# Last down projection by token rows: tokens stationary, 512 weight columns streaming, 32 sampled tokens in fp32 column strips

### What is the reference?

```python
def _swiglu(x, w_gate, w_up, w_down):
    return (jax.nn.silu(x @ w_gate) * (x @ w_up)) @ w_down
...
    x = x + 0.5 * _swiglu(_rmsnorm(x, lw['g_ffn1']), lw['w1_gate'], lw['w1_up'], lw['w1_down'])
...
    x = x + y
    x = x + 0.5 * _swiglu(_rmsnorm(x, lw['g_ffn2']), lw['w2_gate'], lw['w2_up'], lw['w2_down'])
    return x, k_a, v_a, logf_a, conv_new, C, n, m
```

### What does the change do?

The second down projection now has a block of 128 tokens of `hid` stationary and streams 512 weight columns: for a k-tile and half, two token blocks by two column ranges by three fp32r matmuls. The 32 sampled tokens are multiplied in plain fp32 with `hid_sample` (128 x 32) stationary and the raw weights streaming, 256 columns for each of four strips of 32 output partitions, two k-tiles in a burst between the fp32r ones. A raw slot is loaded again only after its strips. `X` is transposed to token rows during `down1a`, copied to `y_rows` and `y_strips`, and VectorE adds the products to these; there is no separate transposition at the end. PSUM use is five banks for products and three for transposes. The narrow groups `down1c` are gone; halves of 1024 columns are kept to the end.

```diff
@@ -90,8 +91,7 @@
     mixer = [("in_a", 4, KD, KD, plain[:6]), ("in_m", 3, KD, KD, plain),
              ("in_o", 2, KD, KD, plain[:4]),
              ("out_a", 1, H, H, plain[:6]), ("out_b", 2, H, H, plain[:5]), ("out_m", 2, H, H, plain)]
-    ending = swiglu[:-1] + [("down{}b", 1, 20, 20, plain), ("down{}c", 2, 20, 20, plain[:4])]
-    for n, part in ((0, swiglu), (0, mixer), (1, ending)):
+    for n, part in ((0, swiglu), (0, mixer), (1, swiglu)):
         for name, count, nk, real, tiles in part:
             out[name.format(n)] = Group(turn, index, nk, real, tiles)
...
@@ -290,9 +290,10 @@
             n0T = l_("n0T", [P, NB * H])
     right_side.close()
     mem.append(swiglu_memory(1))
-    scope, l_ = area("left")
+    scope, r_ = area("right")
     with scope:
-        y_rows = l_("y_rows", [P, 3, D])
+        y_rows, y_strips = r_("y_rows", [P, 2, D]), r_("y_strips", [P, 2, QW])
+        hid_sample = r_("hid_sample", [P, CHUNK, SM])
     block = ctx.enter_context(nc.Block())
...
+    def y_sample_part(half, q):
+        c = half * UW + q * QW
+        return O["y_sample"].rearrange("b t d -> (b t) d")[:, c:c + QW], y_strips[q * SM:(q + 1) * SM, half, :]
+    D1A, D1B = groups["down1a"], groups["down1b"]
...
+        def load_down(g, k0, down):
+            for half in range(2):
+                for kt in range(g.turns):
+                    for pair in range(2):
+                        step = half * 2 * g.turns + 2 * kt + pair
+                        if step >= 2:
+                            sp.wait_ge(sem("raw_used"), strips_used(g, 0) + step - 1)
+                        src = lambda s: down(k0, half * UW)(min(kt * SLOTS + s, g.real - 1))
+                        load_turn(g.turn + half * g.turns + kt, (2 * pair, 2 * pair + 1), src)
...
-        for u in (9, 11):
-            sp.wait_ge(sem("y_rows_ready_v"), u // 2 + 1)
-            sp.dma_start(*y_part(u % 3, 3, 4)).then_inc(sem("y_stored"), 16)
+        sp.wait_ge(banks_free, freed(D1B, 1, 1))
+        for q in range(4):
+            sp.dma_start(*y_sample_part(1, q)).then_inc(sem("y_stored"), 16)
+        for t in range(2):
+            for q in (2, 3):
+                sp.wait_ge(banks_free, freed(D1B, 1, 2 + 2 * t + q - 2 if t + q < 4 else NBANK))
+                sp.dma_start(*y_part(t, q, q + 1)).then_inc(sem("y_stored"), 16)
...
@@ -1361,6 +1386,9 @@
                         dve.wait_ge(sem("silu_ready"), i * 4 + (t0 + j + 1))
                         nc.vector.tensor_tensor(up[:, j, :], up[:, j, :], gate[:, j, :], ALU.mult).then_inc(
                             sem("hid_made"), 1)
+                    for j in range(nj if n == 1 else 0):
+                        dve.wait_ge(sem("hid_made"), i * 4 + (t0 + j + 1))
+                        nc.vector.tensor_copy(hid_sample[:, i * 4 + (f0 + j), :], up[:, j, TP:T])
                     for j in range(nj):
                         dve.wait_ge(sem("hid_made"), i * 4 + (t0 + j + 1))
                         nc.vector.tensor_scalar(hid_hi[:, i * 4 + (f0 + j), :], up[:, j, :], 1.0, None,
...
+                    turn_page(13)
+                if (n, part) == (1, "a"):
+                    for half in range(2):
+                        for kt in range(D1A.turns):
+                            step = 2 * (half * D1A.turns + kt)
+                            x_rows_copy(step)
+                            split_pair(D1A.turn + step // 2 + 1, 0, UW)
+                            x_rows_copy(step + 1)
+                            if kt == D1A.turns - 1:
+                                dve.wait_ge(sem("x_rows_copied"), 4 + 4 * half)
+                                dve.wait_ge(sem("x_rows_copied_v"), 4)
+                                rows_add(D1A, half)
+                            split_pair(D1A.turn + step // 2 + 1, 2, UW)
             d = groups[f"down{n}b"]
             if n == 0:
...
-                split_pair(d.turn + d.turns, 2, groups["down1c"].width)
+                with dve.Fori(1, d.turns) as kt:
+                    for s in range(SLOTS):
+                        split_lo(d.turn + kt, s, UW)
+                split_pair(d.turn + d.turns, 0, UW)
+                rows_add(d, 0)
+                split_pair(d.turn + d.turns, 2, UW)
+                with dve.Fori(1, d.turns) as kt:
+                    for s in range(SLOTS):
+                        split_lo(d.turn + d.turns + kt, s, UW)
+                rows_add(d, 1)
...
+        def x_rows_copy(u):
+            q, t = u // 3, u % 3
+            if u < 12 and t == 2:
+                dve.wait_ge(sem("x_rows_done"), u + 1)
+                for j in range(2):
+                    r = (q % 2 * 2 + j) * SM
+                    ins = nc.vector.tensor_copy(y_strips[r:r + SM, q // 2, :], ps[0:SM, 7, j * QW:(j + 1) * QW])
+                ins.then_inc(sem("x_rows_copied_v"), 1)
+        def rows_add(g, half):
+            turn, gi = g.turn + half * g.turns, g.index + half
+            dve.wait_ge(sem("raw_used"), strips_used(g, half + 1))
+            y = y_strips[:, half, :]
+            nc.vector.scalar_tensor_tensor(y, ps[:, 0, 0:QW], 0.5, y, ALU.mult, ALU.add).then_inc(banks_free, 1)
+            for b in range(4):
+                if b < 3:
+                    dve.wait_ge(bank_done, gi * (NBANK - 1) + (1 + b if b < 2 else NBANK - 1))
+                else:
+                    dve.wait_ge(w_used, (turn + g.turns) * 2 + 2)
+                c = half * UW + b % 2 * 512
+                y = y_rows[:, b // 2, c:c + 512]
+                nc.vector.scalar_tensor_tensor(y, ps[:, 1 + b, :], 0.5, y, ALU.mult, ALU.add).then_inc(
+                    banks_free, 1 if b < 3 else 4)
         def short_half(g, half, scale):
...
-        def down_add(g, i, tile):
-            n = len(g.tiles)
-            for b in range(n):
-                wait_bank(dve, g, g.turn + i * g.turns, g.index + i, b)
-                x = X[:, tile + b, :]
-                nc.vector.scalar_tensor_tensor(x, ps[:, b, 0:T], 0.5, x, ALU.mult, ALU.add).then_inc(
-                    banks_free, 1 if b < n - 1 else NBANK + 1 - n)
-        g = groups["down1c"]
...
-            groups_products(groups[f"down{n}a"], 2, *hid, (hr, 43 * n))
+            if n == 0:
+                groups_products(groups[f"down{n}a"], 2, *hid, (hr, 0))
+            else:
+                for half in range(2):
+                    for kt in range(D1A.turns):
+                        row_products(D1A, half, kt, *hid, (hr, 43), x_to_rows)
...
+                groups_products(groups[f"down{n}b"], 2, *hid, (hr, CHUNK))
+            else:
+                for half in range(2):
+                    for kt in range(D1B.turns):
+                        row_products(D1B, half, kt, *hid, (hr, 43 + CHUNK))
...
+        def x_to_rows(half, step, b):
+            u = half * 2 * D1A.turns + step
+            if u >= 12 or b != 3:
+                return
+            q, t = u // 3, u % 3
+            pe.wait_ge(banks_free, D1A.index * NBANK + NBANK)
+            if q >= 1:
+                pe.wait_ge(sem("x_rows_copied" if t < 2 else "x_rows_copied_v"), 2 * q - 1 + t if t < 2 else q)
+            for j in range(4):
+                n = TT[t][1]
+                ins = tr(ps[0:n, 5 + t, j * P:(j + 1) * P], X[:, q * 4 + j, t * P:t * P + n], ident[:, :])
+            ins.then_inc(sem("x_rows_done"), 1)
+        def strip_products(g, half, step, hid_ready):
+            kt, pair = step // 2, step % 2
+            turn = g.turn + half * g.turns + kt
+            slots = [s for s in (2 * pair, 2 * pair + 1) if kt * SLOTS + s < g.real]
+            pe.wait_ge(hid_ready[0], hid_ready[1] + kt * SLOTS + slots[-1] + 1)
+            for s in slots:
+                k = kt * SLOTS + s
+                pe.wait_ge(w_loaded[s], turn * 32 + 32)
+                for q in range(4):
+                    ins = mm(ps[q * SM:(q + 1) * SM, 0, 0:QW], hid_sample[:, k, :], w_raw[:, s, q * QW:(q + 1) * QW],
+                             start=k == 0, stop=k == g.real - 1, skip_group_check=True)
+            ins.then_inc(sem("raw_used"), 1)
+        def row_products(g, half, kt, hid_hi, hid_lo, hid_ready, between=None):
+            turn, gi = g.turn + half * g.turns + kt, g.index + half
+            for pair in range(2):
+                slots = [s for s in (2 * pair, 2 * pair + 1) if kt * SLOTS + s < g.real]
+                step = 2 * kt + pair
+                if step == 0:
+                    pe.wait_ge(banks_free, gi * NBANK + 1)
+                    strip_products(g, half, 0, hid_ready)
+                pe.wait_ge(w_lo_ready, turn * SLOTS + (2 * pair + 2))
+                pe.wait_ge(hid_ready[0], hid_ready[1] + kt * SLOTS + slots[-1] + 1)
+                for b in range(1, 5):
+                    if step == 0:
+                        pe.wait_ge(banks_free, gi * NBANK + (b + 1))
+                    r, c = (b - 1) // 2 * P, (b - 1) % 2 * 512
+                    for s in slots:
+                        k = kt * SLOTS + s
```

(120 more changed lines are left out.)

### Where does the old version spend its time?

The page is one execution under the profiler, slowest core; times in us unless marked ns, Lnnn a source line. Parts: engine busy times, 40 slices in busy tenths (PEclk is TensorE's granted clock), DMA queues, the critical chain, the costliest instruction groups (busy, mean ns, idle before and its releaser), DMA issues.

```text
span 2281.1 us, 47658 instructions
## 1 busy us (share of the span) xinstructions
PE 2254.9 (99%) x17510; PEld 2219.2 (97%) x17510; DVE 1236.4 (54%) x1941; ACT 836.7 (37%) x1118; POOL 130.7 (6%) x177
## 2 busy tenths in 40 slices
PE   9999999999999999998999999999999999999998
PEld 8999999999999999997999889999999999999998
DVE  6555554345555456466576676655444434554443
ACT  4333333333333344443343433533333333333332
POOL 3311110000000001000001001000000000000000
PEclk9999999999999999999999999999999999999999
DMA  7877764665555544557454656555554545555444
GB/s 204 225 209 202 202 204 166 184 196 165 165 161 178 174 154 158 181 188 283 148 169 126 194 145 184 158 169 164 167 165 166 177 166 172 166 165 166 166 132 151
DMA packets 188222, 399.90 MB, mean 175 GB/s; under 512 B 21244, under 2 KB 46964, under 8 KB 188128
## 3 DMA queue, kind: packets, MB, share of 16 engines
q1 hardware_dynamic: 179504, 376.25, 52.4%
q0 software_dynamic: 8256, 21.77, 3.6%
q10 hardware_dynamic: 368, 0.60, 0.1%
HBM read 380.43 MB, written 18.09 MB: 175 GB/s over the span
## 4 chain that ended last, share of the span: by engine, by line
PE 93%; DVE 4%; DMA 2%; ACT 1%; issue 1%; SPq 0%; ACTq 0%; DVEq 0%
PE ps L2051 29%; PE ps L2053 29%; PE ps L2052 29%; DVE w_lo L1135 1%; DMA w_raw<-in_w_up 1%; ACT w_hi L724 0%; PE ps L2075 0%; PE ps L2135 0%; DMA x_rows<-in_x_sample 0%; DVE rsx L1172 0%; PE ps L2651 0%; PE ps L2136 0%; ACT Sm L947 0%; PE ps L2555 0%; PE ps L2525 0%
## 5 line engine op out<-in xcount | busy, mean ns | idle before, releaser
L1135 DVE TENSOR_TENSOR w_lo<-w_raw,w_hi 128x1024 fp32r<-128x1024 f32 (+3 forms) x732 | 792.8, 1123 | 942.1 <-ACT w_hi L724 941.1
L724 ACT CAST w_hi<-w_raw 128x1024 fp32r<-128x1024 f32 (+3 forms) x732 | 674.6, 968 | 1275.5 <-PE ps L2053 1250.3
L2051 PE MATMUL ps<-x_hi,w_hi 128*128 128x288 f32 (+1 forms) x2752 | 814.3, 296 | 5.5 <-DVE w_lo L1135 3.3
L2053 PE MATMUL ps<-x_hi,w_lo 128*128 128x288 f32 (+1 forms) x2752 | 815.0, 296 | 0.0
L2052 PE MATMUL ps<-x_lo,w_hi 128*128 128x288 f32 (+1 forms) x2752 | 808.9, 294 | 0.0
L2051 PEld LDWEIGHTS ps<-x_hi,w_hi 128*128 128x128 f32 x2752 | 518.9, 189 | 7.6 <-DVE w_lo L1135 2.8
L2052 PEld LDWEIGHTS ps<-x_lo,w_hi 128*128 128x128 f32 x2752 | 522.4, 190 | 0.1
L2053 PEld LDWEIGHTS ps<-x_hi,w_lo 128*128 128x128 f32 x2752 | 517.6, 188 | 0.0
L2051 PE MATMUL ps<-hid_hi,w_hi 128*128 (+1 forms) x1376 | 406.6, 295 | 1.0 <-DVE w_lo L1135 1.0
L2053 PE MATMUL ps<-hid_hi,w_lo 128*128 (+1 forms) x1376 | 407.1, 296 | 0.0
L2052 PE MATMUL ps<-hid_lo,w_hi 128*128 (+1 forms) x1376 | 404.1, 294 | 0.0
(11 more groups left out here) (500 smaller groups left out, 1427.1 us busy)
## 6 DMA issues: line engine op xcount, KB each, us to landing
w_raw<-in_w_gate SPq DMA_DIRECT2D x320, 256.0 KB
w_raw<-in_w_up SPq DMA_DIRECT2D x320, 256.0 KB
w_raw<-in_w_down SPq DMA_DIRECT2D x156, 512.0 KB
w_raw<-in_w_in SPq DMA_DIRECT2D x64, 384.0 KB
w_raw<-in_w_in SPq DMA_DIRECT2D x48, 512.0 KB
w_raw<-in_w_down SPq DMA_DIRECT2D x40, 256.0 KB
key_blocks<-in_cache_k POOLq DMA_DIRECT2D x64, 128.0 KB, 7.0
keys_t<-key_turned POOLq DMA_DIRECT2D x16, 512.0 KB, 5.9
```

The source lines that it names most:

```text
L724: nc.scalar.copy(w_hi[:, slot, 0:width], w_raw[:, slot, 0:width]).then_inc(w_hi_ready, 1)
L1135: nc.vector.tensor_tensor(w_lo[:, slot, 0:width], w_raw[:, slot, 0:width], w_hi[:, slot, 0:width].bitcast(F32), ALU.subtract).then_inc(w_l ...
L2051: mm(out, hi, x_hi[:, k, :], start=first and pair == 0 and s == slots[0], stop=False)
L2053: ins = mm(out, lo, x_hi[:, k, :], start=False, stop=last and pair == 1 and s == slots[-1])
```

### How fast was the old version?

| | |
|---|---|
| time, median of 3 | 2280.15 us (2279.93 to 2281.49) |
| the profiled execution | 2282.7 us, span 2281.1 us |
| granted TensorE clock | 0.996 of full speed |
| TensorE busy | 2254.9 us (99%) |
| VectorE, ScalarE busy | 54%, 37% |
| HBM | 175 GB/s over the span |
| chain that ended last | PE 93%, DVE 4%, DMA 2% |

### Faster or slower?

New time over old: 1.0102, so slower.

The kernel after takes 2303.90 us (median of 4 runs, 2301.90 to 2304.85), the kernel before beside it 2280.04 us (4 runs, 2277.92 to 2281.49): ratio 1.0102, 95% interval 1.0087 to 1.0116. It is slower by 23.9 us.

A forecast was written before the change was run, and what follows sets the result against it. The prediction took TensorE as the bound: +3 us for matmuls and strips over 86 k-tile halves and -2.3 us at the end, net about +1 us, gave 2281 us, range 2268 to 2297.

The forecast's parts named there:

- TensorE sets the time: Around the change: TensorE busy all 50 us of a window at full clock; VectorE and DMA about half used.
- The four strips run side by side: Sampled tokens in the last projection: four fp32 strips of 256 columns overlap and take 0.43 us together.
- Raw slots held for the strips: Weight loads of the last projection: raw weights held only slightly longer than the splits hold them; no time given.
- the price of 512 columns: Last projection's fp32r matmuls: 213 ns of columns plus 9 to 12, say 222 ns each, 2.66 us for twelve.
- filling and draining: Strip bursts of the last projection: some 0.1 us beside 0.43 us of strips, since two k-tiles share a burst.
- the transposes: Transposes of X move earlier at the same cost; 1.54 us of transposes behind the last matmul go from the end.
- +3 us of prices: Last projection: 3.19 us of matmuls and strips against 3.16 before, +0.03 us on each of 86 k-tile halves.
- -2.3 us at the end: Kernel's end: loses 0.47 us of adds and 1.54 us of transposes, and the add now writes the output row.
- The one on the other side, at 2267 us: Last projection: 512-column matmuls at 216 ns and strips filling perfectly, -0.13 us on each of 86; faster had chance 0.32.
- The one at 2318 us: Strips of the last projection overlap only by two, giving about 2318 us; slower as a whole had chance 0.36.

### Why was the prediction wrong?

Forecast was 2281 us, no change within 0.2%, with a range of 2268 to 2297; measured was 2303.9 us, 1.0% slower, outside the range.

**The main cause.** TensorE is the bound before and after, and the new form asks more of it. The work is 86 times that of a k-tile (128 weight rows) for half of the output columns. For each, twelve 512-column matmuls for the 256 prompt tokens take 2.77 us (231.2 ns each) where 24 of 288 columns took 3.17 (132.2 ns each): that saves 0.40 us, 34 us in all. The 32 sampled tokens, now multiplied by themselves in plain fp32 in bursts of strips (one burst holds the strips of two k-tiles), cost 0.60 us, 52 us in all. Net 17.6 us. With all but four of the 44 bursts left out the kernel took 2255 us, 50 us less than with them: their whole price lies on the path.

**What held.** TensorE sets the time. The four strips run side by side: 0.42 us for four of 256 columns, where 1.7 would be needed in a row. A group of four transposes costs the same 0.44 us in its new place. Raw slots held for the strips do not starve TensorE: from 1750 us on it waits only twice, where one half or group follows another.

**First step that failed: the price of 512 columns.** The prediction took a 288-column matmul's 131.6 ns (132.2 by its starts) as 120 ns of columns and a fixed 11.6 ns, and so priced 512 columns at 213 + 9, 222 ns. They cost 231 ns: 9 ns x 12 x 86 = 9 us. What looked like a price for each matmul is nearly all a price for each column, 0.444 ns with some 4 ns beside, by the 117.4, 132.2 and 231.2 ns of 256, 288 and 512 columns. Made as twice as many matmuls of 256 columns, at 117.4 ns each, the same products took about 4 us more (fixed 12 ns would have meant 12 us). The one row that was used to confirm the split, starts 0.12 us apart at 256 columns, fits both: one split gives 117.7 ns there and the other 118.3. All that was to pay for the strips, the overhead of twelve matmuls saved, hung on it. A page that bears on it: the Trainium skill, "TensorE: Matmul & The Clock Gate", section "Back-to-back issue gap", has N / 2.4 + 2.5 ns at the full clock for an isolated matmul, and about 131 ns sustained for 512 columns. Neither is what this fp32r stream shows (216 and 131 against 231), so the measurement decides.

**Second step that failed: filling and draining.** The forecast gave 0.53 us to the strips of a k-tile, 0.43 and "some 0.1" for the burst around it. It is 0.60, 6 us more over 86. A burst costs 0.36 us beside its columns, and no weight load runs for 0.36 us ahead of it and for 0.41 us at its end. Cutting each burst in two added 12 us, 0.32 us for each of 38 more. The trace of before held a part of the number: eight strips of 128 columns take 0.57 us to the next start where their columns need 0.43, so 0.14 us of it; the other 0.2 us, ahead of the first strip and at the matmul behind the last, has to be read from the starts around the burst.

**A term that was missing: the hand-overs.** The order of work between the halves was taken over unexamined. In one place VectorE frees the first bank only after it has copied the last sampled strip of `X`. In the other it does so only after it has split weights that came late, because their load waited for all strips of `down1a`. TensorE stands 1.7 and 3.4 us, and its clock went to the lower level for some 3 us behind each, 8.5 us in all. Before, the two parts took 1.6 us beside their products and transposes. With both orders mended the kernel took 2297.1 us, 7 us less. This is real, and less than a third of the loss.

**A term counted once too often: the transposes.** The forecast moved them "at the same cost" and also took the 1.54 us of those behind the last product off the end, 2.3 us in all. The end is 1.8 us shorter, but its three groups now stand among the products and cost 3 x 0.44 = 1.3 us there; 0.5 us remain.

**The sum.** 17.6 us of prices, 6.9 us of hand-overs (8.5 less 1.6), 1.3 us of transposes moved, less 1.8 us at the end: 24.0 us, where the medians differ by 23.9. The forecast's own sum had +3 us of prices and -2.3 us at the end.

**The rivals of the prediction.** The one on the other side, at 2267 us, stood on a vanishing overhead at 512 columns; it fell with the same row. The one at 2318 us, strips that overlap only by two, is excluded by the 0.42 us for four.

### What carries over to other kernels?

To price a matmul of another width, take the distance of starts at two widths to a tenth of a nanosecond, from the first to the last of many (the count of a window is too high by those on its edges), and fit slope and offset; one width and a clock figure leave the offset open, and an offset is just what a change of tile shape claims to save. A few tokens are cheap as extra columns of a stream that runs anyway (32 of 288 columns, 24 times, is 0.34 us) and dear as a stream of their own, in plain fp32 at four cycles a column, with 0.36 us for each burst between full-width matmuls; if they must be separate, make few and long bursts. Work that moves off the end of a kernel is only gone if its engine has room where it goes. When the banks of one group are handed to the next, look at what VectorE does just ahead of the first release.

### What did the runs show of the hardware?

- An fp32r matmul with 128 x 128 stationary costs 0.444 ns a column at a granted clock of 1.00, not the 0.417 ns of 2.4 GHz, at 256, 288 and 512 columns alike; plain fp32 strips of 256 columns cost 0.42 us, four cycles a column at 2.4 GHz. Why the fp32r column is 1/15 dearer is not settled by any run here.
- Going from fp32r matmuls of full width to four plain fp32 column strips and back costs 0.36 us. The type alone does not show this price: in the trace of before a full-width fp32 matmul of 256 columns right behind an fp32r one takes 0.44 us to the next start, 0.43 of it columns. Nor does a group of four fp32 transposes among such matmuls, be its stationary block 128 or 32 columns wide. What in the strips costs it, no run settles. The lines are the timeline of the kernel before: from the matmul ahead of the group to the second behind it are 0.71 us, less 2 x 0.13 for matmuls leaves 0.44, or 0.11 for each transpose; 12 in a row at the end took 1.54 us, 0.13 each with the way through the array.

```profile
2247.14 0.30 PE L2053 MATMUL ps<-hid_hi,w_lo 128*128 128x288 f32 x1
2247.28 0.60 PE L2651 MATMUL ps<-ident,X 128*128 128x128 f32 x4
2247.63 0.38 PE L2051 MATMUL ps<-hid_hi,w_hi 128*128 128x288 f32 x1
2247.85 0.29 PE L2052 MATMUL ps<-hid_lo,w_hi 128*128 128x288 f32 x1
```

- Behind a wait of about 1.7 us the granted clock may fall to its lower level or not, in kernels with nearly the same work around it. In the kernel after it fell, to 0.50. With the strips left out it stayed at 1.00 behind a wait of 1.8 us between the same halves, as the windows of that run show (the granted clock is the third column from the right; the wait is in the first window and ends in the second), and so it did with the bursts cut in two (1.8 us) and with matmuls of 256 columns (1.7 us). Behind the second wait, of 3.4, 3.4, 2.8 and 4.0 us in these four kernels, it fell each time (0.83 over 10 us); behind the 0.7 and 1.4 us of the mended orders it did not. So of the 3.4 us that the clock cost at the hand-overs, the first half is a matter of the execution.

```profile
1804.00:1806.00 2.00, 1.08 (x7) 0.59 (x4) 1.96 (x4) 0.83 (x1) 0.00 (x0) 1.00 0.03 12
1806.00:1808.00 2.00, 1.16 (x17) 0.58 (x18) 1.91 (x5) 1.17 (x2) 0.00 (x0) 1.00 0.00 0
1808.00:1810.00 2.00, 2.00 (x9) 1.64 (x10) 2.00 (x3) 0.00 (x0) 0.00 (x0) 1.00 0.48 150
```
